# Attention scores issued by sub-head, with the first maximum ahead of the preceding combination

### Which function is being tuned?

```python
def one_block(qblk):
    s = jnp.einsum('bqhad,bkhad->bhaqk', qblk, k).astype(F32) * scale   # a: the two sub-heads
    p = jax.nn.softmax(s, axis=-1)
    a = p[:, :, 0] - lam * p[:, :, 1]
    return jnp.einsum('bhqk,bkhv->bqhv', a.astype(v.dtype), v)
```

### Which lines change?

The scores of a unit were issued with the two sub-heads alternating, behind one wait for both exponentials of the unit before, and with one signal at the end. Now all nine matmuls of sub-head 0 come first, behind a wait for the exponential of sub-head 0 alone, with a signal of their own; then the nine of sub-head 1 in the same way. VectorE waits for each sub-head by itself, and takes maximum 0 of unit n ahead of the combination of unit n-1, maximum 1 behind it. The counts of the other waits on the scores are doubled.

```diff
-                def minus_max(n):
-                    dve.wait_ge(scored, n + 1)
-                    for a in range(2):
-                        src = ps[:, 3 * a, 0:CTX] if n % UN == 0 else ps[:, 3 * a:3 * a + 3, 0:CW]
-                        axis = AX_X if n % UN == 0 else mybir.AxisListType.XY
-                        dve.tensor_reduce(nmax[:, n % 2, a:a + 1], src, axis, ALU.max, negate=True).then_inc(maxed, 1)
+                def minus_max(n, a):
+                    dve.wait_ge(scored, 2 * n + a + 1)
+                    src = ps[:, 3 * a, 0:CTX] if n % UN == 0 else ps[:, 3 * a:3 * a + 3, 0:CW]
+                    axis = AX_X if n % UN == 0 else mybir.AxisListType.XY
+                    dve.tensor_reduce(nmax[:, n % 2, a:a + 1], src, axis, ALU.max, negate=True).then_inc(maxed, 1)
...
+                    if n < UNITS:
+                        minus_max(n, 0)
                     if 1 <= n <= UNITS:
                         combine(n - 1)
                     if n < UNITS:
-                        minus_max(n)
+                        minus_max(n, 1)
...
-                    need(pe, exped, 2 * n)
-                    for c, cols in enumerate(keys):
-                        for step, (a_q, a_k) in enumerate(((qh, kh), (qh, kl), (ql, kh))):
-                            for a in range(2):
-                                rows = slice(a * DH, (a + 1) * DH)
+                    for a in range(2):
+                        need(pe, exped, 2 * n - 1 + a if n else 0)
+                        rows = slice(a * DH, (a + 1) * DH)
+                        for c, cols in enumerate(keys):
+                            for step, (a_q, a_k) in enumerate(((qh, kh), (qh, kl), (ql, kh))):
                                 mm = pe.matmul(ps[:, 3 * a + c, 0:cols.stop - cols.start], a_q[rows, q], a_k[rows, cols],
                                                start=step == 0, stop=step == 2)
-                    mm.then_inc(scored, 1)
+                        mm.then_inc(scored, 1)
```

More of the change, by code:

```diff
@@ L1065, in q_high @@
                     act.wait_ge(roped, 2 * h + 1)
-                    need(act, scored, UN * (h - 1))
+                    need(act, scored, 2 * UN * (h - 1))
                     act.activation(q_hi[h % 2][:], q_of(h), ACT.Copy).then_inc(qk_high, 1)
@@ L1115, in q_low @@
                     pool.wait_ge(qk_high, 2 * h + 1)
-                    need(pool, scored, UN * (h - 1))
+                    need(pool, scored, 2 * UN * (h - 1))
                     pool.tensor_tensor(q_lo[h % 2][:], q_of(h), q_hi[h % 2][:].bitcast(F32), ALU.subtract).then_inc(qk_low, 1)
```

### Where does the old version spend its time?

The page is one execution under the profiler, slowest core; times in us unless marked ns, Lnnn a source line. Parts: engine busy times, 40 slices in busy tenths (PEclk is TensorE's granted clock), DMA queues, the critical chain, the costliest instruction groups (busy, mean ns, idle before and its releaser), DMA issues. The chain is left out here.

```text
span 3039.0 us, 40290 instructions
## 1 busy us (share of the span) xinstructions
PE 2774.5 (91%) x16562; PEld 2646.2 (87%) x16562; DVE 1299.8 (43%) x2051; ACT 827.1 (27%) x1269; POOL 754.6 (25%) x307
## 2 busy tenths in 40 slices
PE   5995887999999999999599996888999999999995
PEld 4994776999999999999489995448999999999994
DVE  5765886753222222222534444554422222222225
ACT  4212665251111111111532222442511111111114
POOL 1553122531111111111321122334321111111110
PEclk9997999999999999999799997998999999999997
DMA  6433100611111111110323335205011111111101
GB/s 235 146 132 73 22 8 15 237 73 46 42 41 41 41 41 41 41 41 0 116 90 142 139 131 204 99 29 215 35 64 42 41 41 41 41 41 41 41 0 63
DMA packets 54309, 225.98 MB, mean 74 GB/s; under 512 B 7168, under 2 KB 14016, under 8 KB 43584
## 3 DMA queue, kind: packets, MB, share of 16 engines
q1 hardware_dynamic: 52624, 224.07, 20.5%
q10 hardware_dynamic: 1584, 0.51, 0.1%
HBM read 190.47 MB, written 29.88 MB: 73 GB/s over the span
## 5 line engine op out<-in xcount | busy, mean ns | idle before, releaser
L360 PE MATMUL ps<-hh,wi_hi 128*128 128x384 f32 x2112 | 707.3, 335 | 0.0
L361 PE MATMUL ps<-hl,wi_hi 128*128 128x384 f32 x2112 | 705.8, 334 | 0.0
L362 PE MATMUL ps<-hh,wi_lo 128*128 128x384 f32 x2112 | 705.7, 334 | 0.0
L754 DVE TENSOR_TENSOR hid<-ps,hid 128x384 f32<-128x384 f32 x132 | 73.6, 558 | 1001.6 <-ACT hid L563 1001.6
L360 PEld LDWEIGHTS ps<-hh,wi_hi 128*128 128x128 f32 x2112 | 396.8, 188 | 0.7 <-issue 0.3
L361 PEld LDWEIGHTS ps<-hl,wi_hi 128*128 128x128 f32 x2112 | 396.8, 188 | 0.7 <-issue 0.3
L362 PEld LDWEIGHTS ps<-hh,wi_lo 128*128 128x128 f32 x2112 | 396.7, 188 | 0.0
L563 ACT ACTIVATE hid<-ps 128x384 f32<-128x384 f32 x132 | 65.0, 492 | 1160.1 <-PE ps L362 1160.0
L634 POOL TENSOR_TENSOR wi_lo<-raw_in,wi_hi 128x2048 fp32r<-128x2048 f32 x44 | 203.1, 4617 | 645.6 <-ACT wi_hi L553 645.5
L765 DVE SCALAR_TENSOR_TENSOR x<-ps,mod,x 128x128 f32<-128x128 f32 (+1 forms) x704 | 327.6, 512 | 81.5 <-PE ps L362 77.0
L362 PE MATMUL ps<-hid_hi,wo_lo 128*128 128x384 f32 x1056 | 352.7, 334 | 0.0
(11 more groups left out here) (242 smaller groups left out, 3898.0 us busy)
## 6 DMA issues: line engine op xcount, KB each, us to landing
raw_in<-in_w_ffn_in_dram SPq DMA_DIRECT2D x44, 1024.0 KB, 4.7
wmt<-in_w_mod_t_dram SPq DMA_DIRECT2D x80, 512.0 KB, 4.2
raw_out<-in_w_ffn_out_dram SPq DMA_DIRECT2D x22, 1024.0 KB, 4.7
gla_spill<-turn SPq DMA_DIRECT2D x24, 576.0 KB, 2.8
raw<-in_w_in_odd_dram SPq DMA_DIRECT2D x24, 512.0 KB, 3.4
x<-in_x_dram SPq DMA_DIRECT2D x8, 1152.0 KB, 10.7
wm<-in_w_mod_dram SPq DMA_DIRECT2D x16, 512.0 KB, 11.1
raw<-in_w_in_even_dram SPq DMA_DIRECT2D x16, 512.0 KB, 3.7
```

The lines of the kernel that those rows point to most:

```text
L360: pe.matmul(acc, w_hi, in_hi, start=first, stop=False)
L361: pe.matmul(acc, w_hi, in_lo, start=False, stop=False)
L362: return pe.matmul(acc, w_lo, in_hi, start=False, stop=last)
L754: dve.tensor_tensor(hid[:, t], ps[:, 2 * t + 1, 0:CW], hid[:, t], ALU.mult).then_inc(hid_done, 1)
```

### How long did it take before?

| what | value |
|---|---|
| median of 3 runs | 3042.46 us (3040.62 to 3045.15) |
| the profiled execution's own time | 3040.77 us |
| span of the profiled execution | 3039.0 us |
| busy: TensorE, VectorE, ScalarE, GpSimd | 91%, 43%, 27%, 25% of the span |
| attention, first to last score matmul | 282.5 to 506.9 us |
| 380 to 430 us: TensorE, VectorE, ScalarE busy | 41.92, 43.22, 33.57 of 50.00 us |
| 380 to 430 us: granted TensorE clock | 0.97 |

### Faster or slower?

New time over old: 1.0207, so slower.

| what | before | after |
|---|---|---|
| median | 3042.19 us (3040.62 to 3045.15, 4 runs) | 3105.53 us (3104.23 to 3106.32, 4 runs) |
| ratio | 1 | 1.0207, 95% interval 1.0189 to 1.0224 |
| span of the profiled execution | 3039.0 us | 3103.7 us |
| first score to start of the last unit's | 282.5 to 505.4 us | 282.7 to 567.2 us |

What follows compares the result with a forecast made beforehand. Attention was taken as bound by a loop through two engines, not TensorE's work. 26 latent units cost 49 us and the other six some 4 us: 53 us together, so 3095 us, range 3077 to 3112 us.

Steps and rivals of the forecast that it cites:

- Sub-head 0 is ready no sooner than both were: Start of a unit: sub-head 0's nine matmuls take as long as nine pairs did, so maximum 0 starts no sooner.
- A unit pays about 1.9 us: Latent unit after a latent one: combination, 1.86 us, joins the loop; 6.47 becomes about 8.4 us; 26 units, 49 us.
- Sub-head 1's scores hide beneath maximum 0 and the combination, so the longer scores cost little: Within a unit: sub-head 1's scores run beneath VectorE's maximum 0 and combination, so TensorE's doubled score time costs little itself.
- The earlier wait returns little: Before sub-head 0's scores: small return, as TensorE idled only 5.0 us before scores for the latent exponentials.
- a doubled score time: TensorE's scores in a unit: issued one sub-head after the other, they were expected to take twice as long.

### Why was the prediction right in direction, and 10 us short?

**Main cause.** The change put VectorE's combination of the two softmaxes into the loop that sets the pace of attention. Before, VectorE combined the preceding block while TensorE computed scores, at no cost. Behind maximum 0 it delays maximum 1, and with it the copy-outs that TensorE needs before it can turn the probabilities and go on to the next scores. With that reordering alone, and the scores as they used to be, the kernel took 3114.1 us against 3044.2, more than the 3105.5 of the whole change. With the combination cut to 128 of 1,152 columns, the whole change took 3074.4 us, half of the loss less.

**"Sub-head 0 is ready no sooner than both were": right.** The forecast read from the paired score records that the two sub-heads run side by side in different row halves, and that issuing one after the other loses this. Maximum 0 started 1.87 us into the unit, both maxima used to start at 1.90. There was thus no gap ahead of the combination to use. The Trainium skill, "TensorE: Matmul & The Clock Gate", Part 3, "The mechanism", says that matmuls in different row groups overlap; the trace of the kernel before agrees, with pairs of score matmuls 0.17 us apart, where in the kernel after a single one takes that step.

**"A unit pays about 1.9 us": a little too much at 2.4 GHz, too little at 1.2 GHz.** This is the step that was mis-sized. At 2.4 GHz units went from 6.60 to 8.26 us: the forecast took 1.86 us for the combination with its two small operations, and between the maxima they take 1.70, since the first of them starts within the tail of maximum 0, and maximum 1 within the tail of the combination. At 1.2 GHz units went from 7.66 to 10.56 us, and there were 8 of them among 27 instead of 5. One price for all units, at a clock taken as given, came to 53 us (3095 us in all, 3077 to 3112) where 63 were measured. That the time stayed within the range owes something to luck: with the reordering on VectorE alone, where 17 units ran at 1.2 GHz, it was 3114.1 us.

**"Sub-head 1's scores hide beneath maximum 0 and the combination, so the longer scores cost little": right at 2.4 GHz, and at 1.2 GHz for maximum 1 alone.** At 2.4 GHz the scores ended 2.85 us into the unit, and maximum 1 did not start before 4.93. At 1.2 GHz they take 5.02 us; maximum 1, 6.34 us into the unit, still does not wait for them, but the products with the values come behind them, and VectorE waits up to 1.62 us for these before it can copy out. Nor is the order of scores a small thing by itself: with that alone, VectorE as before, the kernel took 3068.6 us, 24 more than the kernel before. The two costs do not add up (24 and 70 would be 94, not 63), because a unit waits for the later of two chains: at 2.4 GHz the one through VectorE's maxima and combination takes 8.1 us, the one through the longer scores, the products with the values and the side job 7.5.

**"The earlier wait returns little": right.** With sub-head 0 made to wait for both exponentials again the kernel took 3107.0 us, against 3105.5 for the change.

**What the clock did.** With the reordering on VectorE alone, TensorE idled 81 us ahead of turning the probabilities, against 44 in the changed kernel and 36 in the kernel before, and 17 of 27 units ran scores at 1.2 GHz, against 8 and 5. That the changed kernel, with longer scores and so less idling, beats the one with the reordering alone fits this; no run held the clock fixed, so it isn't shown apart. The same page of the Trainium skill, Part 1, "What's actually happening", says that TensorE's default is the throttled clock and that activity releases it; the runs agree with that, as far as 5, 8 and 17 slow units go with 36, 44 and 81 us of idling.

### What carries over to other kernels?

Before an operation is moved ahead of another on an engine, see beneath what the displaced one was hidden: the combination was free only because TensorE's scores took as long. Splitting a signal helps only if the first half is ready earlier; here the matmuls had run side by side, and the first half, issued by itself, was ready no sooner (1.87 us against 1.90). Where an engine's clock is seen to fall after waits, as TensorE's was here, price a new wait at both clocks, and look at how many stretches change sides.

### What did the runs show of the hardware that was not expected?

Issuing one sub-head after the other did not double the time of the scores, though the forecast spoke of a doubled score time: they took 2.84 us against 1.84 (2.4 GHz), 15 steps where the pairs took 9 and a doubling would be 18. In the trace after, a seventh matmul starts at 394.80, 0.01 us behind the sixth (394.79), and that step and the next two are doubled. The records name the tiles, not the row half, but one of them carries the signal that follows the ninth and last matmul of sub-head 0: in all 32 latent units it is the twelfth of the eighteen to start (at 395.31 us in this unit). So three matmuls of sub-head 1 started ahead of it, though they come behind it in program order, and ran beside the last three of sub-head 0. The page of the Trainium skill named above, Part 3, "The mechanism", says that matmuls start and end strictly in program order; the trace differs in the starts, and it decides here.
